# Instruction order from modelled queue landings, Exp/Ln roots in the first norms, and another memory layout of the attention stage

### What is the reference?

```python
def hybrid_layer(h, ...):
    a = rmsnorm(h, g_mix)
    z = a @ w_in
    q, k, v, r, alow, u, vg = split_cols(z, IN_SIZES)
    log_a = jax.nn.log_sigmoid((alow @ w_a2 + b_a)) / GLA_TAU
    o, s_new = gla_recurrence(q, k, v, log_a, s0)       # gated linear attention, state passed on
    o = rmsnorm(o, g_gla_norm).reshape(...) * jax.nn.silu(r)
    u = jax.nn.gelu(u); vn = layernorm(jax.nn.gelu(vg), g_gmlp_ln, b_gmlp_ln)
    m = rmsnorm(chunk_spatial_gate(u, vn, w_s, b_s), g_gmlp_out)
    h = h + jnp.concatenate([o, m], axis=-1) @ w_out
    f = rmsnorm(h, g_ffn)
    gate, up = split_cols(f @ w_ffn_in, (D_FF, D_FF))
    h = h + (jax.nn.silu(gate) * up) @ w_ffn_out
    pe = rmsnorm(p_l @ w_ple, g_ple)
    return h + pe * jax.nn.sigmoid(rmsnorm(h, g_ple_gate) @ w_ple_gate), s_new, vn
# rmsnorm: x * rsqrt(mean(x*x) + 1e-6) * g; a final rmsnorm follows the layer
```

### What was edited?

Three things. First, for the first list the order is computed in five passes: `_pass` makes a list schedule with landing times of large DMAs (70 kB of the source and more) taken from a table, and `_landings` recomputes the table from the issue times with two queues that share the rate, averaging with the last table. Later lists keep the model of before. Second, the norms of the `xp` and `xm` tiles take the reciprocal root as Exp(-0.5 * Ln(x + eps)) on ACT, in place of Sqrt on ACT and a reciprocal on DVE; the ACT instruction that opens the kernel is Exp in place of Sqrt. Third, the working buffers of the attention stage are allocated in another sequence from the top of their region, so that the gMLP vectors loaded into that memory afterwards lie over `ggla`, `silur` and `stmp`, and no longer over `ggla`, `attb`, `on`, `ojunk`, `oss` and `stmp`.

```diff
+DMA_LAG = {"hw": 1.6, "sw": 4.0}
+DMA_FIRST = 5.0
+DMA_END = 1.0
...
     def _order(self, ops, deps):
+        land, start = {}, dict(self.efree)
+        for _ in range(5 if self.model0 else 1):
+            self.efree = dict(start)
+            order, issued = self._pass(ops, deps, land)
+            land = self._landings(ops, issued, land)
...
+        return order
+
+    def _landings(self, ops, issued, old):
+        qs = {"hw": [], "sw": []}
+        for i, t in issued:
+            o = ops[i]
+            if o.nb >= 7e4:
+                q = "sw" if o.e == "pool" else "hw"
+                qs[q].append([max(t + DMA_LAG[q], DMA_FIRST if self.model0 else 0.0), o.nb, i])
+        land, t = {}, 0.0
+        while qs["hw"] or qs["sw"]:
+            act = [q for q in qs if qs[q] and qs[q][0][0] <= t]
...
+            r = 1.03 * DMA_RATE / len(act)
+            dt = min([qs[q][0][1] / r for q in act] + [nxt - t])
+            t += dt
+            for q in act:
+                qs[q][0][1] -= r * dt
+                if qs[q][0][1] < 1.0:
+                    land[qs[q].pop(0)[2]] = t + DMA_END
+        return {i: (v if i not in old else 0.5 * v + 0.5 * old[i]) for i, v in land.items()}
+
+    def _pass(self, ops, deps, land):
...
-                me, ot = ("dma_sw", "dma_hw") if o.e == "pool" else ("dma_hw", "dma_sw")
-                t0 = max(bt, efree.get(me, 0.0))
-                full = o.nb / DMA_RATE
-                both = max(0.0, efree.get(ot, 0.0) - t0)
-                d0 = t0 + (2 * full if both >= 2 * full else full + both / 2)
...
+                issued.append((i, bt))
+                if self.model0:
+                    if o.nb >= 7e4:
+                        fin[i] = max(bt + 3.6 + o.nb / DMA_RATE, land.get(i, 0.0))
+                else:
...
-        S.op("act", lambda: nc.scalar.activation(out=pcol[:, 0:1], in_=pcol[:, 0:1], func=AF.Sqrt, bias=EPS, scale=1.0), reads=[Bpcol],
-             writes=[Bpcol], cost=0.2, boost=5000.0, tab="sqrt")
+        S.op("act", lambda: nc.scalar.activation(out=pcol[:, 0:1], in_=pcol[:, 0:1], func=AF.Exp), reads=[Bpcol],
+             writes=[Bpcol], cost=0.2, boost=5000.0, tab="exp")
...
         def xnorm_p1(x_, Bx_, xn, Bxn, ss, Bss):
             Bxn = list(Bxn)
             ACT(xn, x_, AF.Square, [Bx_], Bxn + [Bss], D, scale=float(D) ** -0.5, accum_out=ss[:, 0:1])
-            RSTD(ss[:, 1:2], ss[:, 0:1], [Bss], [Bss])
+            ACT(ss[:, 1:2], ss[:, 0:1], AF.Ln, [Bss], [Bss], 1, bias=EPS)
+            ACT(ss[:, 1:2], ss[:, 1:2], AF.Exp, [Bss], [Bss], 1, scale=-0.5)
             STT(xn, x_, ss[:, 1:2], gmix, ALU.mult, ALU.mult, [Bx_, Bss] + Bgmix, Bxn, D)
...
-        attb, Battb = pair([128, 4, 128], BF16, "attb")
-        on, Bon = pair([128, 1024], BF16, "on")
+        silur, Bsilur = pair([128, 1024], BF16, "silur", 2)
+        stmp, Bstmp = pair([128, 512], F32, "stmp")
         ojunk, r_ = MI.T([128, 256], BF16, "r")
         Bojunk = S.buf("ojunk", r_)
         oss, Boss = pair([128, 8], F32, "oss")
-        stmp, Bstmp = pair([128, 512], F32, "stmp")
-        silur, Bsilur = pair([128, 1024], BF16, "silur", 2)
         Tt, r_ = MI.T([128, 4, 256], F32, "r")
+        attb, Battb = pair([128, 4, 128], BF16, "attb")
+        on, Bon = pair([128, 1024], BF16, "on")
```

More of the change, by code:

```diff
@@ L94, in __init__ @@
         self.dl = None
+        self.model0 = True
     def buf(self, name, rng=None):
@@ L236, in flush @@
             order = self._order(ops, deps)
+            self.model0 = False
         for i in order:
@@ L240, in _order @@
     def _order(self, ops, deps):
+        land, start = {}, dict(self.efree)
[3 more added lines that the diff above has]
+            land = self._landings(ops, issued, land)
+        print("[model] window of %d ops: %.1f us; engines %s" % (len(ops), self.model, {k: round(v, 1) for k, v in self.last.items() if k != "table"}))
+        return order
[9 more added lines that the diff above has]
+            act = [q for q in qs if qs[q] and qs[q][0][0] <= t]
+            nxt = min(qs[q][0][0] for q in qs if qs[q] and q not in act) if any(qs[q] and q not in act for q in qs) else 1e9
+            if not act:
+                t = nxt
+                continue
+            r = 1.03 * DMA_RATE / len(act)
[7 more added lines that the diff above has]
+    def _pass(self, ops, deps, land):
         n = len(ops)
@@ L256, in _order @@
         fin = [0.0] * n
-        order = []
+        order, issued = [], []
         slack = 0.0 if any(o.dl is not None for o in ops) else SLACK
@@ L285, in _order @@
                     fin[i] = bt + o.cost + o.nb / DMA_RATE
-                me, ot = ("dma_sw", "dma_hw") if o.e == "pool" else ("dma_hw", "dma_sw")
-                t0 = max(bt, efree.get(me, 0.0))
-                full = o.nb / DMA_RATE
-                both = max(0.0, efree.get(ot, 0.0) - t0)
-                d0 = t0 + (2 * full if both >= 2 * full else full + both / 2)
[L291 to L295, removed]
+                issued.append((i, bt))
[3 more added lines that the diff above has]
+                else:
+                    me, ot = ("dma_sw", "dma_hw") if o.e == "pool" else ("dma_hw", "dma_sw")
+                    t0 = max(bt, efree.get(me, 0.0))
+                    full = o.nb / DMA_RATE
+                    both = max(0.0, efree.get(ot, 0.0) - t0)
+                    d0 = t0 + (2 * full if both >= 2 * full else full + both / 2)
+                    if both > 0:
+                        efree[ot] = efree[ot] + min(both / 2, full)
+                    efree[me] = d0
+                    if o.nb >= 7e4:
+                        fin[i] = d0 + o.cost
             else:
@@ L313, in _order @@
         self.model = tmax
-        print("[model] window of %d ops: %.1f us; engines %s" % (n, tmax, {k: round(v, 1) for k, v in efree.items() if k != "table"}))
+        self.last = dict(efree)
         self.efree = {"table": efree.get("table")}
-        return order
+        return order, issued
     def finish(self):
```

### Where does the old version spend its time?

One profiled execution on the slowest core, in us unless ns is written; L12 is line 12 of the kernel. 1 busy time (PEld: TensorE's weight loads), 2 busy tenths in 40 slices (PEclk: granted clock), 3 DMA queues, 4 the chain that ended last, 5 costly groups with the idle time before them and its releaser, 6 DMA issues.

```text
span 1827.2 us, 26969 instructions; the slowest of 8 cores (1819.9 to 1827.2 us)
## 1 busy us (share of the span) xinstructions
PE 1774.8 (97%) x10012; PEld 945.1 (52%) x10012; DVE 788.9 (43%) x1232; ACT 522.4 (29%) x932; POOL 142.0 (8%) x139
## 2 busy tenths in 40 slices
PE   4899999999999999999999999999999999999996
PEld 2465545544544566555555555555656565644443
DVE  6565524634533520242424151515151515167886
ACT  4854525655611320000000000000000000017886
POOL 1001212222000000000000000000000000000000
PEclk9899999999999999999999999999999999999998
DMA  9951486065575272424242433334242433376332
GB/s 259 229 128 60 137 199 148 2 116 109 150 145 110 41 127 47 93 47 93 47 84 55 74 66 66 74 57 83 48 90 48 82 58 71 71 146 121 87 100 79
DMA packets 57272, 175.59 MB, mean 96 GB/s; under 512 B 17972, under 2 KB 19380, under 8 KB 53304
## 3 DMA queue, kind: packets, MB, share of 16 engines
q0 software_dynamic: 28960, 108.60, 33.2%
q1 hardware_dynamic: 27896, 64.74, 10.7%
q10 hardware_dynamic: 288, 0.52, 0.1%
HBM read 259.90 MB, written 18.87 MB: 153 GB/s over the span
## 4 chain that ended last, share of the span: by engine, by line
PE 93%; DMA 2%; DVE 2%; ACT 1%; issue 1%; SPq 0%; ACTq 0%; DVEq 0%
PE pf L510 92%; DMA arena<-xp 2%; PE pf L520 2%; ACT arena L472 1%; DVE arena L482 1%; SPq L200 0%; DVE arena L759 0%; DVE arena L490 0%; ACT L472 0%; ACT arena L476 0%; ACT L503 0%; ACTq L200 0%; DVE pf L490 0%; ACT arena L503 0%; DVEq L146 0%
## 5 line engine op out<-in xcount | busy, mean ns | idle before, releaser
L510 PE MATMUL pf<-arena 128*128 128x512 bf16 (+4 forms) x9352 | 1736.2, 350 | 17.4 <-DVE arena L482 3.7
L510 PEld LDWEIGHTS pf<-arena 128*128 128x128 bf16 (+1 forms) x9352 | 902.0, 99 | 835.2 <-issue 34.3
L482 DVE TENSOR_TENSOR arena<-pf,arena 128x512 f32<-128x512 f32 (+3 forms) x657 | 431.4, 661 | 787.4 <-PE pf L510 726.5
L472 ACT ACTIVATE arena<-pf 128x384 bf16<-128x384 f32 (+4 forms) x310 | 160.2, 527 | 978.1 <-PE pf L510 960.8
L472 ACT ACTIVATE arena<-arena 128x512 f32<-128x512 f32 (+8 forms) x124 | 128.2, 1045 | 91.6 <-DVE arena L482 38.1
L490 DVE SCALAR_TENSOR_TENSOR arena<-arena 128x2048 bf16<-128x2048 f32 (+4 forms) x66 | 117.4, 1790 | 12.3 <-DMA arena<-arena 4.3
L200 POOL DMA_DIRECT2D arena<-w_f x55 | 39.0, 710 | 999.9 <-PE pf L510 940.5
L482 DVE TENSOR_TENSOR arena<-arena 128x512 f32<-128x512 f32 (+7 forms) x122 | 91.1, 758 | 55.6 <-ACT arena L472 39.8
L486 POOL TENSOR_TENSOR arena<-arena 128x1024 f32<-128x1024 f32 (+1 forms) x34 | 76.3, 2251 | 266.1 <-ACT arena L476 124.9
L490 DVE SCALAR_TENSOR_TENSOR arena<-pf,arena 128x128 f32<-128x128 f32 (+4 forms) x136 | 54.8, 454 | 45.7 <-PE pf L510 31.8
L476 ACT COPY arena<-pf 128x1024 bf16<-128x1024 bf16 (+2 forms) x51 | 48.9, 969 | 84.1 <-PE pf L520 81.0
(11 more groups left out here) (33 smaller groups left out, 117.5 us busy)
## 6 DMA issues: line engine op xcount, KB each, us to landing
arena<-w_f POOLq DMA_DIRECT2D x44, 1024.0 KB, 9.6
arena<-w_f POOLq DMA_DIRECT2D x11, 2048.0 KB, 14.8
arena<-xm SPq DMA_DIRECT2D x18, 1024.0 KB, 10.5
arena<-w_tok POOLq DMA_DIRECT2D x8, 2048.0 KB, 20.8
arena<-xp SPq DMA_DIRECT2D x8, 1024.0 KB, 18.4
arena<-st SPq DMA_DIRECT2D x16, 512.0 KB, 4.6
sso<-arena SPq DMA_DIRECT2D x16, 512.0 KB, 2.9
arena<-w_out POOLq DMA_DIRECT2D x4, 2048.0 KB, 26.0
```

What stands on the lines that cost most here:

```text
L472: S.op("act", lambda: nc.scalar.activation(out=out, in_=in_, func=func, **kw), reads=reads, writes=writes, cost=c_act(n, ptr) + (0.17 if " ...
L482: S.op("dve", lambda: nc.vector.tensor_tensor(out=out, in0=a, in1=b, op=op), reads=reads, writes=writes, cost=c_dve(n, rate))
L510: ins = nc.tensor.matmul(o, lhsT=l, rhs=r, start=st, stop=sp_)
```

### What were the times without the change?

| | before |
|---|---|
| median of the timed runs | 1830.63 us (1829.62 to 1832.37) |
| the profiled execution's own time | 1828.47 us |
| span of its slowest core | 1827.2 us (cores 1819.9 to 1827.2) |
| PE busy | 1774.8 us (97%) |
| DVE, ACT, POOL busy | 788.9, 522.4, 142.0 us |
| chain that ended last, by engine | PE 93%, DMA 2%, DVE 2%, ACT 1%, issue 1% |
| ACT table loads, lines 472 and 503 | 40 and 39, of 1283 ns each |

### What was expected?

PE was taken to bound the kernel, idle 28.6 us of the first 100 us. Order 3 + 1, roots 3 + 1 and layout 0 made 8 us, taken as 7: 1823.6 us, range 1815 to 1831.5.

### Did it help?

About level: a run takes 0.30% less time than it did.

The changed kernel takes 1825.84 us (median) against 1830.97 us before. The ratio is 0.9970, 95% interval [0.9957, 0.9982]. Measured once more, with the experiments, the ratio was 0.9972 [0.9960, 0.9983]. The profiled execution took 1825.84 us; its slowest core spans 1824.5 us, against 1827.2 us before.

What follows compares the result with a forecast made beforehand.

Steps and rivals of the forecast that it cites:

- Order: At 40.86 us, small ACT operation moved ahead of a Square awaiting an xp tile: about 3 us, plus about 1 us of clock.
- Roots: First 100 us: nearly all of eight ACT table loads (10.2 us) go; 3 us of PE's gap and 1 us of clock.
- the time taken from ACT comes out at the end: Two or three removed table loads lie on the chain to products releasing PE at 83.45 us: 3 us of the gap.
- The clock: Behind the shortened PE gaps in the first 100 us: 1 us from the order and 1 us from the roots.
- PE hardly waits behind the first 100 us: Behind the first 100 us PE hardly waits, so what the start saves is saved at the end.
- took 1 us off for loads still landing: Work moved earlier meets weights and xm tiles still landing (DMA share 0.94), so 7 us was taken instead of 8.
- Layout: Other sequence of the attention's working buffers: touches no wait of PE that the author finds, 0 us.
- The way to the slower side: Landings modelled too early put blocked operations ahead in several engines' orders: three new 2.98 us waits, gains gone, 1838 us; slower 0.12.

### Why was the prediction right, and where three of its terms were not?

The forecast was 1823.6 us, a gain of 7 us. By the medians the gain is 5.1 us, and by the two measured ratios 0.30% and 0.28%, so the direction and the range held. That the number came near is partly luck: the order and the roots, forecast at 7 us together, gave about 2.6 us, and the layout, forecast at nothing, about as much.

**The main cause.** PE runs through the same matmuls up to the sample attention with less idle time and at a higher clock, and one later wait of PE is gone. The new order and the Ln/Exp roots, taken together without the new layout, measure a ratio of 0.9986 [0.9976, 0.9996], about 2.6 us. The new layout brings the ratio to 0.9972 [0.9960, 0.9983], about 2.6 us more; the two intervals overlap, so the size of this part is open, though not its mechanism. The mean span of the eight cores, over all executions compared, scatters less than the slowest core: it is 1.9 us shorter than before with the new order alone, 3.0 us with the roots too, and 4.3 us with the layout too (give or take 0.3, 0.5 and 0.6 us at 95%). By this measure the order alone is the largest of the three steps.

**Order (forecast 3 us of wait and 1 us of clock).** The mechanism was right: the small ACT operation now stands ahead of the Square that waits for its tile, and PE's wait of 2.98 us is gone. The size was not. With the new order alone the ratio was 0.9991 [0.9981, 1.0000], 1.6 us. The 2.98 us were those of the slowest core; over the eight cores that wait was 0.41 to 2.98 us, 1.9 us in the median, and the new order alone takes 1.5 us off PE's idle time up to the sample attention.

**Roots (forecast 3 us and 1 us).** All eight loads went, as forecast. The Trainium skill (ScalarE: Activation LUTs, section "Table sets: the hidden batching unit") has Ln and Exp in one set; the trace agrees, with no load between 3 and 100 us. The step that failed is that the time taken from ACT comes out at the end. Added to the new order, the roots bring the ratio from 0.9991 to 0.9986, about 0.9 us and inside the noise (1.1 us in the mean span of the cores). With Ln and Exp put into the old order, instruction for instruction, the ratio was 0.9997 [0.9986, 1.0008]: the Exp was ready at 77.55 us, but the product waited until 80.02 us behind another norm in DVE's fixed order. With the roots alone, scheduled anew by the old landing model, PE's wait at 43 us was 3.12 to 4.92 us on the eight cores, more than before, and the ratio was 1.0017 [0.9984, 1.0050]. Putting Sqrt and reciprocal back into the changed kernel, in its order, cost 0.37%, 6.8 us; that is not the worth of the roots, since this order was computed for Ln and Exp, and the new order computed for Sqrt, with the old layout, is 0.18% faster than that kernel.

Whether order and roots help each other is not shown by the times: 0.09% for the new order alone, 0.03% for Ln and Exp put into the old order, 0.14% for both, each give or take 0.1%. At the start of the state sums (median of the cores) it looks so: 84.0 to 84.9 us when both parts are there, 88.9 to 91.1 us when either is missing. But with the order alone seven more matmuls stand ahead of that point, and the way from there to the sample attention is 1.6 us shorter.

**The clock (forecast 2 us in all).** Here the forecast held. Up to the state sums PE's mean granted clock is 0.94 before and 0.98 after (medians of the cores), and for the same matmuls up to the sample attention PE is busy 1.7 us less.

**What was given back.** The forecast held that PE hardly waits behind the first 100 us, so that what the start saves is saved at the end, and took 1 us off for loads still landing. With both parts and the new layout the state sums start 4.3 us earlier, but PE's wait of 2.7 us at about 160 us ends only 2.5 us earlier, as medians over the cores; in a second profile of the same kernel it was 5.1 and 3.9 us. Between these two points PE is idle for 5.1 us in place of 3.3 us (4.5 us in the second profile), which is what was given back. New is a wait for a copy on DVE at 96 to 100 us, 0.50 to 1.66 us on all eight cores and on none before. On core 0 of the changed kernel (start, length, instruction, idle before):

```profile
92.68 1.91 ACT L515 ACTIVATE arena<-arena 128x2048 bf16<-128x2048 f32 x1 [3.40 <-DMA arena<-xm]
...
95.37 2.35 DVE L533 SCALAR_TENSOR_TENSOR arena<-arena 128x2048 bf16<-128x2048 f32 x1 [3.51 <-ACT arena L515]
...
97.64 0.68 DVE L522 COPY arena<-pf 128x1024 bf16<-128x1024 bf16 x1
...
98.47 0.61 PE L563 MATMUL pf<-arena 128*128 128x128 bf16 x8 [1.13 <-DVE arena L522]
```

An xm tile lands late, its norm (95.37 us) stands ahead of the copy in DVE's order, and PE waits for the copy. The DMA engines are busy at a share of 1.01 between 90 and 100 us; before it was 0.53 in the median of the cores and 0.19 on the slowest one. So work that came earlier meets xm tiles still landing. How much of what was given back this is was not tried by a run of its own: the transposes that the copy reads end at 97.34 us, so the norm holds it back by only 0.3 us of the 1.13.

**Layout (forecast 0).** The step that failed is "touches no wait of PE that I find": it rests on the slowest core alone, core 5, and that is one of three of the eight that lacked the wait. On core 2 before, between 400 and 1300 us, it is plain (in total, times, longest):

```profile
PE pf L520 <- DVE arena L490: 2.6, 1, 2.6
```

In the old layout `g_gout` was loaded into memory that the attention's last transposes read. Without the new layout the scheduler had left these until 436 us, the load then took 16.0 us beside the 2 MB output weights, and PE waited for the norm that uses it, 0 to 2.5 us on the eight cores, 1.3 us in the mean. In the new one it goes over buffers that are free by 370 us, and the wait is on no core. The Trainium skill (DMA: Bandwidth & Descriptors, section "Issuing engines are not separate DMA queues") says that transfers of different issuing engines interleave on the same engines; the trace agrees: a vector of the same size took 3.3 us at 422 us, before those weights were in flight. The early load of `g_gout` is no faster, 16.9 us on core 0 of the changed kernel, beside other weights; it only has time in hand.

**The way to the slower side.** The fear that landings modelled too early would block several engines did not come true in the changed kernel. With the roots alone, by the model of before, PE's wait at 43 us did grow. The price put on it, 1838 us for three new waits of 2.98 us, is a little low: 1830.6 + 3 x 2.98 is 1839.6 us.

### What carries over to other kernels?

Time taken from an engine that is not the bottleneck is worth only what the fixed order lets through: follow the freed operation to what stands ahead of its user on the next engine before it is counted. Where a scheduler lays the order, compare kernels that are both scheduled for the instructions they have: a swap in a fixed order also pays for the order's misfit. Read the waits on all cores, not on the slowest alone, since the slowest core of one execution can lack a wait that most others have. Put what is loaded early over memory whose last reader runs early, and look up when that reader really runs, since a scheduler may leave it for long.

### What did the runs show of the hardware that was not expected?

After the same wait of 2.7 us at about 160 us, the clock fell in most cores of the changed kernel and in few of the kernel before. The windows of 150 to 170 us on core 0 (busy time of PE, PEld, DVE, ACT, POOL; then granted clock, DMA share, GB/s), before and then after:

```profile
150.00:170.00 20.00, 17.10 (x100) 8.68 (x98) 15.59 (x25) 8.22 (x9) 3.96 (x2) 1.00 0.33 106
```

```profile
150.00:170.00 20.00, 17.30 (x94) 9.04 (x93) 15.55 (x25) 8.22 (x9) 3.90 (x2) 0.91 0.33 106
```

A mean of 1.00 is the level of 2.4 GHz throughout, and 0.91 has a stretch at 1.2 GHz in it. In 150 to 172 us it is under 1.00 on 7 of the 8 cores after (8 in the second profile) and on 2 before, though PE stood idle for as long. With the new order alone it was 2 cores, and in the other kernels of this study 5 to 7. From the end of the wait to the transposes behind the next 88 matmuls it is 19.5 us on the cores at 1.00; on the others it is 20.3 us before and 20.6 to 21.1 us after. So the fall took 0.8 to 1.6 us of the lead on such a core; why the clock fell in one kernel and not in the other stays open.
